# A decoder layer on eight cores: powers and phases from a table of turns, and a new order of the state sums

### What is the reference?

```python
dt = exp(log_dt); mag = exp(lr * dt)
abar = mag * (cos(li * dt) + 1j * sin(li * dt))        # 32 groups x 64 states
bbar = (abar - 1) / lam * b
s[t] = abar * s[t-1] + bbar @ u[t]                      # along the sequence
y = Re(c @ s) + d_skip * u
k, v = split(mem @ w_kv)                                # 256 memory tokens
```

### What does the change do?

- **Powers and phases.** VectorE computes the angle of one step in turns, multiplies it by a table of 0 to 127, takes off whole turns; ScalarE makes sine and cosine of the whole table in four instructions. VectorE makes the powers of the real magnitude by seven doublings and multiplies them by sine and cosine. The first 64 columns of the same table are the phases. Powers stand in rising order, so the chunks of x are reversed on the host.
- **Low halves of kv** go from GpSimd to VectorE, between the steps of the state sums, where mem is split too. GpSimd keeps the low half of u0, copies and small tables.
- **TensorE's order.** Power transposes and state sums come straight after g1, then the transposes of B, then b/q, then its transposes and key/value. The product of B and u takes 32 rows of u at a time instead of a masked copy of u with 128 rows (the mask products on VectorE go).
- **Ring.** Ten slots in place of eight; bu_room is no place of its own any more. The tiles for phases, `tmp` and kT share other tiles.
- **Inputs.** The parameters, identity and the step table come in one transfer on SyncE behind the first four; before, three came on ScalarE's queue. The bias rows are picked by a repeated column of the identity, not by a table of selectors.

```diff
-SLOTS = 8
+SLOTS = 10
 # TensorE
+            stream("g1", GATE_BANK[1], own_x, KD, bias=2)
+            pe.wait_ge(s.powers_ready, 1)
+            pe.wait_ge(s.uo_out, 1)
...
-                            last = pe.matmul(bu[:, b * BP:(b + 1) * BP, :], BT[:, c, b, :], uTx[:, b].rearrange("p q t -> p (q t)"),
-                                             start=True, stop=True)
+                            for q in range(BP):
+                                at = slice(q * 2 * GCH, (q + 1) * 2 * GCH)
+                                last = pe.matmul(bu[:, b, q, :], BT[at, c, b, :], uT[at, b, :], start=True, stop=True)
 # ScalarE
+            for i, (c, turns) in enumerate(((SIN, TURN), (COS, -TURN))):
+                act.wait_ge(s.angles, i + 1)
+                act.activation(phases[:, c], angle[c][:, :, 0:OWN + 1], ACT.Sin, bias=quarter[:, c:c + 1], scale=turns).then_inc(s.sines, 1)
+                act.activation(late_phases[c], angle[c][:, :, OWN + 1:], ACT.Sin, bias=quarter[:, c:c + 1], scale=turns).then_inc(s.sines, 1)
 # VectorE
+            tt(angle[SIN], each_step, sv(TURNS).unsqueeze(2).broadcast_to(table), ALU.mult)
+            link(dve.tensor_scalar(angle[COS], angle[SIN], MAGIC, MAGIC, ALU.add, ALU.subtract))
+            split_lo(2, 3)
+            dve.tensor_tensor(angle[SIN], angle[SIN], angle[COS], ALU.subtract).then_inc(s.angles, 1)
+            dve.wait_ge(s.angles, 1)
+            dve.scalar_tensor_tensor(angle[COS], angle[SIN], -1.0, angle[SIN], ALU.mult, ALU.max).then_inc(s.angles, 1)
...
+            while m < CHUNK - 1:
+                n = min(m, CHUNK - 1 - m)
+                tt(pw[0][:, :, m + 1:m + n + 1], pw[0][:, :, 1:n + 1], pw[0][:, :, m:m + 1].broadcast_to([P, PAIRS, n]), ALU.mult)
+                m += n
+            dve.wait_ge(s.sines, 4)
+            for c, out_c in ((SIN, 1), (COS, 0)):
+                link(dve.tensor_tensor(pw[out_c][:, :, 0:OWN + 1], pw[0][:, :, 0:OWN + 1], phases[:, c], ALU.mult))
+                link(dve.tensor_tensor(pw[out_c][:, :, OWN + 1:], pw[0][:, :, OWN + 1:], late_phases[c], ALU.mult))
+            dve.memset(small[:, 40:41], 0.0).then_inc(s.powers_ready, 1)
...
+                if a == 1:
+                    split_mem()
+                split_kv(*((0, 2), (2, 3), (3, 5))[a - 1])
```

More of the change, by code:

```diff
@@ L44 @@
 CHUNKS = S // CHUNK
-OWN0 = 3 * CHUNK
+LAST0 = 3 * CHUNK
+OWN0 = PREFIX
 D_FF = 4 * D
@@ L222, in build @@
         mT, x1, res = (part(powers, (3 + i) * HALF, HALF) for i in range(3))
-        tmp64 = part(tmp, 0, PAIRS, OWN)
+        tmp64, kT = part(bu_room, 0, PAIRS, OWN), part(bu_room, PAIRS * OWN, HEADS, M)
+        angle = [part(x_room, 2 * KS * (S + P), PAIRS, CHUNK), pw[1]]
+        late_phases = [part(kv_room, c * PAIRS * (CHUNK - OWN - 1), PAIRS, CHUNK - OWN - 1) for c in range(2)]
+        phase_r, phase_i = (phases[:, c, :, 1:] for c in (COS, SIN))
         Bd = part(bd_room, 0, 2, PAIRS, 2 * GCH).rearrange("p c q (g e) -> p c q g e", g=2)
@@ L239, in build @@
         eps = small[:, 24:26]
+        quarter = small[:, 26:28]
         s = namedtuple("Semaphores", SEMAPHORES)(*[stack.enter_context(nc.semaphore(n)) for n in SEMAPHORES])
@@ L318, in add_rows @@
                 for h in range(2):
-                    last = pe.matmul(ps[h * OWN:(h + 1) * OWN, b, :], sel[:, row + h, :], biases[:], start=start, stop=stop)
+                    last = pe.matmul(ps[h * OWN:(h + 1) * OWN, b, :], ident[:, row + h:row + h + 1].broadcast_to([P, OWN]), biases[:],
+                                     start=start, stop=stop)
                 return last
@@ L427, in _ @@
                 last.then_inc(s.e_done, 1)
-            pe.wait_ge(s.bq_out, 2)
-            pe.wait_ge(s.e_out, 2 * CB - 1)
-            for i in range(4):
-                last = transpose(ps[:, BQT_BANK, i * P:(i + 1) * P], bq_rows[:, i * P:(i + 1) * P])
-            last.then_inc(s.bq_T, 1)
             pe.wait_ge(s.conv_read, 1)
@@ L446, in _ @@
             last.then_inc(s.m_done, 1)
+            pe.wait_ge(s.bd_ready, 6)
+            for c in range(2):
+                for b in range(CB):
+                    last = transpose(ps[:, BT_BANK[c], b * P:(b + 1) * P], Bd[:, c, b * BP:(b + 1) * BP].rearrange("p q g c -> p (q g c)"))
+                last.then_inc(s.bt_done, 1)
+            for kt in range(KD):
+                w = unit(FIRST["bq"] + kt // 2)[:, (kt % 2) * D:(kt % 2 + 1) * D]
+                for i, b in enumerate((B_BANK, Q_BANK)):
+                    for h in range(2):
+                        at = i * CW + h * (CW // 2)
+                        last = pe.matmul(ps[h * OWN:(h + 1) * OWN, b, 0:CW // 2], own_x(kt), w[:, at:at + CW // 2],
+                                         start=kt == 0, stop=kt == KD - 1)
+                if kt % 2:
+                    last.then_inc(s.unit_used, 1)
+            pe.wait_ge(s.bq_out, 2)
+            pe.wait_ge(s.bt_out, 2)
+            for i in range(4):
+                last = transpose(ps[:, BQT_BANK, i * P:(i + 1) * P], bq_rows[:, i * P:(i + 1) * P])
+            last.then_inc(s.bq_T, 1)
             pe.wait_ge(s.mem_lo, 2)
@@ L972, in _ @@
+            tt(sv(T1), lr, lr, ALU.mult)
+            tt(sv(T2), li, li, ALU.mult)
+            tt(sv(T1), sv(T1), sv(T2), ALU.add)
+            link(dve.reciprocal(sv(RDEN), sv(T1)))
+            ar, ai = (pw[c][:, :, 1] for c in range(2))
             link(dve.tensor_scalar(sv(T1), ar, -1.0, None, ALU.add))
```

294 lines of the change are left out of this document (114 added, 180 removed).

### What does the profiler show before the change?

How to read it: one execution, slowest core, us unless ns; L and a number is a source line. 1 busy time by engine, 2 the same in 40 slices (tenths; PEclk the granted TensorE clock), 3 DMA queues, 4 the chain that set the end, 5 groups by cost and what they waited for, 6 DMA issues and landing times.

```text
span 263.3 us, 2873 instructions; the slowest of 8 cores (256.3 to 263.3 us)
## 1 busy us (share of the span) xinstructions
PE 226.8 (86%) x1130; PEld 116.3 (44%) x1130; DVE 121.9 (46%) x204; ACT 62.4 (24%) x101; POOL 96.3 (37%) x124
## 2 busy tenths in 40 slices
PE   0299899999999309999999999997999999997681
PEld 0146787543567307888634633433333333331220
DVE  0658999409814699996994132005001022110005
ACT  1066137701029101330134430502002022100000
POOL 3134889999879997873104000000000000000000
PEclk9999999999888655888888888886788888999997
DMA  7999999999999985443989999999999999999941
GB/s 177 218 348 332 291 311 334 340 335 322 352 337 324 343 302 187 162 159 146 312 270 311 331 346 326 357 329 345 340 342 345 334 346 330 326 337 344 304 167 40
DMA packets 12142, 77.68 MB, mean 295 GB/s; under 512 B 1488, under 2 KB 1872, under 8 KB 3296
## 3 DMA queue, kind: packets, MB, share of 16 engines
q1 hardware_dynamic: 11520, 76.81, 88.3%
q10 hardware_dynamic: 608, 0.67, 1.0%
HBM read 77.22 MB, written 0.26 MB: 294 GB/s over the span
## 4 chain that ended last, share of the span: by engine, by line
PE 49%; POOL 26%; DMA 16%; DVE 5%; issue 3%; ACT 1%; SPq 0%; DVEq 0%
PE ps L313 29%; DMA u_room<-in_units 10%; DMA ring<-in_xT 5%; POOL tmp L671 4%; POOL tmp L674 4%; PE ps L295 4%; PE ps L296 3%; PE ps L297 3%; POOL powers L673 3%; POOL powers L672 3%; POOL powers L670 3%; POOL powers L675 2%; PE ps L288 2%; PE ps L319 2%; POOL phase_r L672 2%
## 5 line engine op out<-in xcount | busy, mean ns | idle before, releaser
L313 PE MATMUL ps<-ring,x_room 128*64 128x512 f32 x160 | 41.0, 663 | 3.8 <-DMA ring<-in_units 3.8
L295 PE MATMUL ps<-w_parts,x_parts 128*128 128x512 f32 x72 | 31.3, 434 | 12.0 <-POOL w_parts L728 10.7
L296 PE MATMUL ps<-w_parts,x_parts 128*128 128x512 f32 x72 | 30.3, 420 | 0.0
L297 PE MATMUL ps<-w_parts,x_parts 128*128 128x512 f32 x72 | 30.1, 419 | 0.0
L760 ACT ACTIVATE w_parts<-ring 128x1024 fp32r<-128x1024 f32 x19 | 20.0, 1059 | 40.3 <-PE ps L297 37.8
L313 PEld LDWEIGHTS ps<-ring,x_room 128*64 128x64 f32 x160 | 11.9, 150 | 31.3 <-issue 24.7
L1163 DVE TENSOR_SCALAR x_room<-ps,vec 128x64 f32<-128x64 f32 x16 | 4.5, 284 | 41.6 <-PE ps L288 41.2
L313 PE MATMUL ps<-ring,xo 128*64 128x512 f32 x96 | 23.5, 642 | 0.0
L295 PEld LDWEIGHTS ps<-w_parts,x_parts 128*128 128x128 f32 x72 | 14.9, 207 | 17.9 <-issue 13.3
L728 POOL TENSOR_TENSOR w_parts<-ring,w_parts 128x1024 fp32r<-128x1024 f32 x8 | 19.6, 2462 | 4.3 <-ACT w_parts L760 4.2
L1133 DVE BATCH_NORM_STATS2 small<-ps 128x6 f32<-128x512 f32 x2 | 1.4, 700 | 37.6 <-PE ps L335 25.1
(11 more groups left out here) (224 smaller groups left out, 347.7 us busy)
## 6 DMA issues: line engine op xcount, KB each, us to landing
ring<-in_units SPq DMA_DIRECT2D x53, 1024.0 KB, 16.2
x_room<-in_units SPq DMA_DIRECT2D x6, 1024.0 KB, 18.6
u_room<-in_units SPq DMA_DIRECT2D x3, 1024.0 KB, 16.7
bu_room<-in_units SPq DMA_DIRECT2D x3, 1024.0 KB, 17.1
kv_room<-in_units SPq DMA_DIRECT2D x2, 1024.0 KB, 15.0
ring<-in_xT SPq DMA_DIRECT2D x2, 512.0 KB, 9.4
ring<-in_units SPq DMA_DIRECT2D x2, 512.0 KB, 12.4
ring<-in_xT SPq DMA_DIRECT2D x1, 1024.0 KB, 16.0
```

Of the source, the lines that this page charges most:

```text
L295: pe.matmul(dst, lhs[0], rhs[0], start=start, stop=False)
L296: pe.matmul(dst, lhs[0], rhs[1], start=False, stop=False)
L297: return pe.matmul(dst, lhs[1], rhs[0], start=False, stop=stop)
L313: last = pe.matmul(ps[h * OWN:(h + 1) * OWN, b, :], rows, w[:, h * HALF:(h + 1) * HALF], start=start, stop=stop)
```

### How fast was the old version?

| | |
|---|---|
| time, median of 3 runs | 263.75 us (262.43 to 264.29) |
| profiled execution, slowest core | span 263.3 us |
| spans of the 8 cores | 256.3 to 263.3 us |
| PE busy | 226.8 us (86%) |
| DVE, ACT, POOL busy | 121.9, 62.4, 96.3 us |
| moved from HBM | 77.22 MB, 294 GB/s over the span |

### Did it help?

Run time went down by 4.5%.

| | before | after |
|---|---|---|
| time, median of the first comparison | 264.02 us | 250.61 us (250.11 to 252.38) |
| ratio of the two, 95% interval | | 0.9548 (0.9504 to 0.9592) |
| the same on two other chips | | 0.9607 (0.9535 to 0.9679) and 0.9447 (0.9404 to 0.949) |
| profiled execution, core 1 | span 263.3 us | span 250.6 us |
| key/value on core 1 | 98.4 to 130.0 us | 87.4 to 116.7 us |

Single executions, and of some kernels in the experiments most of them, had cores at a low clock from early on and took up to 267 us; the ratios leave these out, which is why a ratio is not the quotient of two medians and why two results rest on one execution.

What follows compares the result with a forecast made beforehand. The prediction took the weight transfer queue, running short in mid-kernel, as the bound: 263.3 - 15.9 + 5.7 = 253.1 us on core 1. It forecast 254 us, range 249 to 260.5.

Steps and rivals of the forecast that it cites:

- The loss in the middle: Weight queue in mid-kernel: transfer time lost while it runs short falls from 15.9 to 5.7 us.
- the prediction's second sum: If TensorE rather than the queue bounds core 1 from key/value on: 263.3 - 9.8 = 253.5 us.
- key/value starts at 91.4: TensorE's start of the key/value product on core 1: at 91.4 us instead of 98.4.
- The wait ahead of key/value: TensorE after b/q: a new 3.8 us wait for ScalarE's copies and the first low half, b/q's transposes inside it.
- Key/value itself: Key/value product: 25.0 us of matmuls, 2.3 for B and u, 1.0 low clock, 0.5 low-half waits; ends at 120.2.
- Powers in time: VectorE's chain of powers and copies takes 13.5 us, ready at 65.5 against g1's end at 67.5.
- Transfers: Units for conv, xo and glub go out in time; queue busy until 117, glua's first bytes at 122.7, 5.7 us lost.
- Eight slots would have held it up: Ring: b/q's slots come free at 81 to 88; ten slots suffice for the queue's need at 88.8, eight would not.
- The losses are more likely too small than too large: Reason for raising the forecast from the sum of 253.1 us to 254.
- no core is held at 0.81: Rival on core clocks: a core like core 3 then decides, giving 249 us; chance 0.12.
- Powers late: Rival: VectorE's chain takes 20 us instead of 13.5, TensorE waits 4.7 us ahead of the transposes; 258 to 259, chance 0.15.
- Low halves behind slow state sums: Rival: state sums on VectorE stay slow and delay the low halves, key/value ends at 134; 264 to 267 us, chance 0.08.

Runs made afterwards that it cites:

- a_bytes: The changed kernel with only the first half of four late weight units sent, 2.1 MB less to transfer; median 251.25 us.
- a_pe_less: The changed kernel with one of two output halves left out in eight of the sixteen down-projection units, all transfers kept; 251.4 us, ratio 0.9629.
- a_late9: The changed kernel with seven more linked VectorE operations of 1.24 us ahead of the powers-ready signal; 257.4 and 257.6 us, ratio 0.9791.
- b_kvlo_dve2: The kernel before with only the key/value low halves moved to VectorE, three of them behind the first state-sum step; 255.1 us, ratio 0.9732.
- a_kvlo_pool: The changed kernel with the eight key/value low halves back on GpSimd; 253.1 us in one execution.

### Why was the prediction right, and where its steps were off?

The forecast was 254 us (249 to 260.5), the median 250.6. The two are not of one case: the forecast assumes a slowest core at 0.81, and only one of the four executions had one, the profiled one, with 252.4 us. In it the sum can be followed: 253.1 against a span of 250.6.

- **The loss in the middle: right in kind. That the queue bounds core 1: not shown.** The loss went from 15.9 to 3.1 us, and the span by nearly the same amount. The size was off by 2.6 (5.7 predicted), as much as the sum (253.1 - 250.6 = 2.5). But key/value on core 1 ended 3.5 us earlier than predicted (116.7 against 120.2), and behind it TensorE, at 0.81, waited for transfers only twice, 1.8 us together; before it was 5.0 in six waits:

```profile
233.41 5.75 PE L318 MATMUL ps<-ring,x_room 128*64 128x512 f32 x20 [0.41 <-DMA ring<-in_units]
240.59 2.31 PE L318 MATMUL ps<-ring,x_room 128*64 128x512 f32 x8 [1.43 <-DMA ring<-in_units]
```

  From the end of key/value core 1 took 133.9 us, 133.3 before, so the prediction's second sum, with TensorE as the bound from there on (253.5), is borne out as well as the first. The two differ by 0.4 us, and core 1 cannot tell them apart. On the cores at full clock the queue is the bound, as predicted: behind key/value TensorE waited 16.5 to 19.6 us for transfers on cores 2 to 7, and a_bytes gained on such cores and not on those at 0.86.
- **The step that was mis-sized is "key/value starts at 91.4"**; it started at 87.4. g1 ended at 65.9 instead of 67.5: the half microsecond added for a later start was not to be seen there, g0 began 0.9 earlier (49.1 against 50.1) and g1's product took 7.0 instead of 7.6. The 20.1 us of transposes, state sums, B and b/q took 18.5, with a wait of 0.78 for the last copy in it that the sum had left out. The rows that priced them came from a core at 0.81 from 68 us on; this time core 1 stayed at 1.00 up to 80 (state sums 3.95 instead of 4.50, b/q 7.67 instead of 8.58), which no step of the prediction foresaw. The wait ahead of key/value took 3.1 us, with b/q's transposes in it, instead of 3.8.
- **Key/value itself: 29.3 us, predicted 28.8.** The products took 0.26 each as said; the first eleven, at a low clock, 1.4 more together (1.0 predicted); B and u 2.3 as said; waits for low halves 0 on core 1 (1.2 on some others) instead of 0.5. The Trainium skill, TensorEngine Tiling (Array Packing), "When to Use Tiling", by which four row groups would have made B and u 1.1 us (an estimate from that page), is not borne out: 64 records took 2.38 at 0.81 and 2.01 at full clock, about the state sums' pace, and 1.8 times faster than the old 4.2, not four times. What sets this pace was not tested. For columns the same section has two tiles of 64, and a_pe_less agrees (1.93 against 1.94 us).
- **Powers in time: right.** The chain with its copies took 13.5 us (50.6 to 64.1), as worked out; the slack was 1.8, predicted 2. A table load of 1.28 us ahead of ScalarE's sines, which the prediction left out, cost nothing: they were done at 55.4, and the products began at 57.9.
- **Transfers: right in kind.** All units up to glub went out in time, the dip came ahead of glua, at 115 to 119 (117 to 123 predicted). "Eight slots would have held it up" was right, but for the smaller of two reasons (1.5 of 3 to 4 us on core 1, nothing on three others).
- **"The losses are more likely too small than too large"**, the 0.9 us from the sum to the forecast, went the wrong way.
- **The rival "no core is held at 0.81" was given too little.** In three of the four executions of the first comparison no core's mean clock was under 0.96; their slowest spans were 248.3 to 249.0 (249 predicted for that case, as a span) and their times 250.1 to 250.8. The median comes from these, so that it fell inside the range by way of a rival with a chance of 0.12 and not by the forecast's own case. What I had against it, that three times before lay within 0.7%, told nothing of the clock: on the last chip the kernel before took 259.9 and 260.5 us without a pair of cores at 0.86, and 260.3 to 263.2 with one.
- **"Powers late"** did not happen and was priced rightly: in a_late9 7.3 us of wait came through to the end of key/value and of the program (257.5 us).
- **"Low halves behind slow state sums"**: the mechanism is real and did not strike, because GpSimd was quiet. b_kvlo_dve2 shows its price, 3.4 to 7.3 us of wait, when it is not. The Trainium skill, SBUF — State Buffer, "Who interferes with whom", has a VectorE instruction with two SBUF inputs contend with a GpSimd one that reads SBUF, and not, outside VectorE's two-port modes, one with at most one SBUF input. The rows of a_kvlo_pool agree for the first (2.58 us beside GpSimd, 0.42 without it), and rows of the kernel before for the second: beside two GpSimd operations, one of VectorE with both inputs in SBUF took 1.26 us, the next, with one in PSUM, 0.42 (core 1, VectorE and then GpSimd):

```profile
89.63 1.26 DVE L909 TENSOR_TENSOR u_room<-u_room 128x256 f32<-128x256 f32 x1
90.92 0.42 DVE L1050 TENSOR_TENSOR u_room<-u_room,ps 128x256 f32<-128x256 f32 x1
```

```profile
89.32 1.28 POOL L671 TENSOR_TENSOR tmp<-phase_i 128x512 f32<-128x512 f32 x1
90.69 1.32 POOL L672 TENSOR_TENSOR phase_r<-phase_r,tmp 128x512 f32<-128x512 f32 x1
```

### What carries over to other kernels?

Where a transfer queue runs empty, find the unit that is last to get a place and follow back what frees it; here that was the end of one product, and nearly all of the gain is that product ending 13 us earlier, whether the queue or TensorE carries the rest. Moving work between two engines whose operations stretch each other (0.42 to 2.58 us here) has to be priced on both: low halves on VectorE alone, with GpSimd still at work beside the sums, gave 6.8 of 14.6 us. And a step moved ahead for the sake of another can uncover copies that it used to hide: a version with TensorE's old order and earlier splits was 1.3 us faster still.

### What was not expected of the hardware?

- An operation of VectorE with two SBUF inputs that meets a running GpSimd tensor operation ends about when that one ends: 2.48 to 2.58 instead of 0.42 us, three times in a row beside three GpSimd operations (a_kvlo_pool), while one with an input in PSUM kept its 0.42 (the kernel before, 90.92).
- The low clock came in pairs of cores. In all records cores 0 and 1, 2 and 3, 4 and 5, 6 and 7 have nearly the same mean clock, to 0.04 (a_bytes: cores 2 and 3 at 0.863 and 0.868, the other six at 0.97 to 0.995).
- Leaving out one of two 64-column matmuls that run side by side saved nothing (1.93 against 1.94 us for a unit, at full clock).
